# Expert stages of a three-layer block: w1 of the fourth expert loaded into x and h, and the w1 refills one expert ahead

### What is the reference?

```python
def expert_block(args):
    tok, e = args
    xr = xt[tok]
    return (jax.nn.silu(xr @ w1[e]) * (xr @ w3[e])) @ w2[e]

y = lax.map(expert_block, (row_tok.reshape(-1, MOE_ROW_BLOCK), blk_e)).reshape(-1, D)
w_row = jnp.where(row_ok, gate[pair], 0.0).astype(y.dtype)
out = jax.ops.segment_sum(y * w_row[:, None], seg, num_segments=N + 1)[:N]
```

### What was edited?

1. w1 of expert 3 is loaded in two halves to x (once `rows_ready` and `placed` say that x has been read) and to h (once all gathers are done). TensorE's pass over w1 of expert 3 reads these.
2. The slots of w1 are used otherwise: experts 0 to 2 as before, and expert n from 4 on uses slot (n-1) % 3. refill(k, off) now issues w1 of n+1, then w3(n), then w2(n-1). w1(4), w1(5) and w1(6) wait for w1_used >= n-2 of the n of their refill, that is 1, 2 and 3; w1(7) and all later ones wait for one count more than w1 of the same refill did: w1(n+1) for w1_used >= n-1. The waits of w3 and w2 are unchanged.
3. Refills address an expert by its number and not by pair and parity.

```diff
+    SPARE = 3
+    LOADS_W1 = tuple(1 + len(range(4 + slot, E, 3)) for slot in range(3))
...
+        self.w1_of, self.w3_of = (w.rearrange("e (p c) n -> e p c n", p=P) for w in (w1, w3))
+        self.w2_of = w2.rearrange("e (half p c) n -> e p half c n", half=2, p=P)
...
+    def load_spare(self, sp, half, place):
+        src = self.w1[self.SPARE % 2, self.SPARE // 2][:, half * 4:half * 4 + 4]
+        sp.dma_start(place.rearrange("p t n -> p (t n)").rearrange("p (c n) -> p c n", c=4), src).then_inc(self.spare_landed, 16)
...
+        sp.wait_ge(rows_ready, TILES)
+        sp.wait_ge(placed, 1)
+        experts.load_spare(sp, 0, x)
         sp.wait_ge(steps_ready, 1)
+        sp.wait_ge(gathered, len(GATHERS))
+        experts.load_spare(sp, 1, h)
         rounds = steps(sp)
         with sp.Fori(0, rounds) as r:
+            def refill_w1(k, off):
+
+                early = isinstance(k, int) and k == 0 and off <= experts.SPARE + 3
+                sp.wait_ge(w1_used, r * E + k * 6 + (off - 3 if early else off - 2))
+                experts.load_w1_of(sp, (off - 1) % 3, k * 6 + off)
+
+            def refill_w3(k, off):
+
+                sp.wait_ge(up_done, r * E + k * 6 + (off - 2))
+                experts.load_w3_of(sp, off % 3, k * 6 + off)
+
             def refill_down(k, off):
 
                 sp.wait_ge(down_done, r * E + k * 6 + (off - 2))
-                experts.load_down(sp, off % 3, off % 2, k * 3 + off // 2)
-
-            def refill_up(k, off):
-
-                slot, u, pair, done = off % 3, off % 2, k * 3 + off // 2, r * E + k * 6 + (off - 2)
-                sp.wait_ge(w1_used, done)
-                experts.load_w1(sp, slot, u, pair)
-                sp.wait_ge(up_done, done)
-                experts.load_w3(sp, slot, u, pair)
+                experts.load_down_of(sp, off % 3, k * 6 + off)
 
             def refill(k, off):
 
-                refill_up(k, off)
+                refill_w1(k, off + 1)
+                refill_w3(k, off)
                 if not (isinstance(k, int) and k * 6 + off == 3):
                     refill_down(k, off - 1)
 
@@ -223,11 +250,13 @@
             last = E // 6
             refill(last, 0)
             refill_down(last, 0)
-            refill_up(last, 1)
+            refill_w3(last, 1)
             refill_down(last, 1)
```

More of the change, by code:

```diff
@@ L89, in __init__ @@
         self.rt_landed = stage.sem("router_landed")
+        self.spare_landed = stage.sem("spare_landed")
         self.w1_landed, self.w3_landed, self.w2_landed = ([stage.sem(f"{w}_landed{u}") for u in range(3)]
@@ L101, in load_w3, with load_w1_of, load_w3_of, load_down_of @@
         sp.dma_start(self.slots[slot][1], self.w3[u, pair]).then_inc(self.w3_landed[slot], 16)
+    def load_spare(self, sp, half, place):
+        src = self.w1[self.SPARE % 2, self.SPARE // 2][:, half * 4:half * 4 + 4]
+        sp.dma_start(place.rearrange("p t n -> p (t n)").rearrange("p (c n) -> p c n", c=4), src).then_inc(self.spare_landed, 16)
+    def load_w1_of(self, sp, slot, e):
+        sp.dma_start(self.slots[slot][0], self.w1_of[e]).then_inc(self.w1_landed[slot], 16)
+    def load_w3_of(self, sp, slot, e):
+        sp.dma_start(self.slots[slot][1], self.w3_of[e]).then_inc(self.w3_landed[slot], 16)
+    def load_down_of(self, sp, slot, e):
+        sp.dma_start(self.slots[slot][2].rearrange("p (half c) n -> p half c n", half=2), self.w2_of[e]).then_inc(self.w2_landed[slot], 16)
     def load_up(self, sp, slot, u, pair):
@@ L290, in tensor, with up @@
             nc.tensor.matmul(XG[n % len(XG)], h[:, t, c * P:(c + 1) * P], sel[t], start=True, stop=True).then_inc(gathered, 1)
-        def up(w, out, landed, used, u, slot, nth):
-            pe.wait_ge(landed[slot], nth * 16)
+        spare = [part.rearrange("p t n -> p (t n)")[:, c * FF:(c + 1) * FF] for part in (x, h) for c in range(4)]
+        def up(w, out, landed, used, u, nth):
+            pe.wait_ge(landed, nth * 16)
             for c in range(DC):
@@ L297, in up, with up_first @@
                     m = nc.tensor.matmul(out[64 * half:64 * half + 64, :], xw[:, u, c, :],
-                                         w[:, c, half * HALF:(half + 1) * HALF],
+                                         w[c][:, half * HALF:(half + 1) * HALF],
                                          start=(c == 0), stop=(c == DC - 1), skip_group_check=True)
             m.then_inc(used, 1)
-        def up_first(e, u, slot, nth, fresh=False):
+        def up_first(e, u, place, fresh=False):
+            slot, nth = place
             pe.wait_ge(xw_ready, e + 1)
@@ L306, in up_first @@
                 pe.wait_ge(hm_ready, e - 1)
-            up(experts.slots[slot][0], H1[u], w1_landed, w1_used, u, slot, nth)
+            if slot is None:
+                up(spare, H1[u], experts.spare_landed, w1_used, u, nth)
+            else:
+                up([experts.slots[slot][0][:, c] for c in range(DC)], H1[u], w1_landed[slot], w1_used, u, nth)
         def up_second(u, slot, nth):
-            up(experts.slots[slot][1], H3[u], w3_landed, up_done, u, slot, nth)
+            up([experts.slots[slot][1][:, c] for c in range(DC)], H3[u], w3_landed[slot], up_done, u, nth)
         def turn(e):
@@ L359, in turn_of, with first_of @@
                 return off % 3, r * experts.LOADS[off % 3] + k * 2 + (off // 3 + 1)
+            def first_of(k, off):
+                if isinstance(k, int) and k * 6 + off == experts.SPARE:
+                    return None, r * 2 + 2
+                slot = off if isinstance(k, int) and k * 6 + off < experts.SPARE else (off - 1) % 3
+                nth = 1 if isinstance(k, int) and k * 6 + off < experts.SPARE else k * 2 + ((off + 2) // 3)
+                return slot, r * experts.LOADS_W1[slot] + nth
             def step(k, off):
@@ L366, in step @@
                 u, second = off % 2, isinstance(k, int) and k * 6 + off == 1
-                up_first(e, u, slot, nth, second)
+                up_first(e, u, first_of(k, off), second)
                 q = r * PAIRS + (k * 3 + off // 2)
@@ L377, in step @@
                 down(e - 1, *before, second)
-            up_first(base, 0, *turn_of(0, 0), True)
+            up_first(base, 0, first_of(0, 0), True)
             up_second(0, *turn_of(0, 0))
@@ L391, in tensor @@
             down(base + (E - 2), *turn_of(last, 0))
-            up_first(base + (E - 1), 1, *turn_of(last, 1))
+            up_first(base + (E - 1), 1, first_of(last, 1))
             up_second(1, *turn_of(last, 1))
```

### What does the profiler show before the change?

One profiled execution on the slowest core, in us unless ns is written; L12 is line 12 of the kernel. 1 busy time (PEld: TensorE's weight loads), 2 busy tenths in 40 slices (PEclk: granted clock), 3 DMA queues, 4 the chain that ended last, 5 costly groups with the idle time before them and its releaser, 6 DMA issues. The chain is left out here.

```text
span 2038.1 us, 28418 instructions
## 1 busy us (share of the span) xinstructions
PE 1897.1 (93%) x11286; PEld 982.1 (48%) x11286; DVE 544.3 (27%) x1266; ACT 362.1 (18%) x804; POOL 3.1 (0%) x7
## 2 busy tenths in 40 slices
PE   6999999988888999999989888999999999989887
PEld 3444555444444345555544444455545555544443
DVE  1344322211222324422221112324544211111112
ACT  2332200000000232300000000224323111111111
POOL 0000000000000000000000000000000000000000
PEclk9999999999999999999999999999999999999999
DMA  9979999999999985799999999742238999999997
GB/s 359 301 260 348 385 422 425 425 427 425 425 426 405 301 293 200 320 425 422 427 424 426 425 426 424 268 149 100 83 124 354 379 424 423 427 424 426 425 427 292
DMA packets 128832, 727.05 MB, mean 357 GB/s; under 512 B 19327, under 2 KB 25834, under 8 KB 79610
## 3 DMA queue, kind: packets, MB, share of 16 engines
q1 hardware_dynamic: 127464, 725.26, 88.1%
q10 hardware_dynamic: 1298, 0.78, 0.2%
HBM read 724.17 MB, written 1.84 MB: 356 GB/s over the span
## 5 line engine op out<-in xcount | busy, mean ns | idle before, releaser
L297 PE MATMUL psum<-arena,norm_w 128*64 128x256 f32 x6144 | 700.1, 381 | 52.1 <-DMA arena<-in_moe_w_dram 31.8
L297 PEld LDWEIGHTS psum<-arena,norm_w 128*64 128x64 f32 x6144 | 434.1, 137 | 316.8 <-issue 54.9
L328 PE MATMUL psum<-arena,hT 128*64 128x512 f32 x1536 | 349.6, 597 | 35.0 <-DMA arena<-in_moe_w_dram 21.2
L409 DVE TENSOR_TENSOR hT<-psum,arena 64x512 f32<-64x512 f32 x128 | 88.2, 689 | 520.9 <-PE psum L328 520.0
L328 PEld LDWEIGHTS psum<-arena,hT 128*64 128x64 f32 x1536 | 107.3, 137 | 243.8 <-issue 220.9
L501 ACT ACTIVATE hT<-psum 128x256 f32<-128x256 f32 x96 | 36.9, 384 | 1002.8 <-PE psum L297 1002.8
L348 PE MATMUL psum<-hT 128*128 128x512 f32 x384 | 177.6, 605 | 7.7 <-DVE hT L409 6.0
L2389 PE MATMUL psum<-arena,hT 128*128 128x512 f32 (+1 forms) x352 | 152.5, 582 | 0.5 <-DVE hT L2749 0.5
L348 PEld LDWEIGHTS psum<-hT 128*128 128x128 f32 x384 | 69.0, 189 | 97.9 <-issue 85.0
L762 DVE COPY hT<-psum 128x256 f32<-128x256 f32 x96 | 40.8, 425 | 261.8 <-PE psum L316 261.8
L2389 PEld LDWEIGHTS psum<-arena,hT 128*128 128x128 f32 x352 | 64.3, 190 | 67.1 <-issue 63.9
(11 more groups left out here) (434 smaller groups left out, 1175.9 us busy)
## 6 DMA issues: line engine op xcount, KB each, us to landing
arena<-in_moe_w_dram SPq DMA_DIRECT2D x192, 2048.0 KB, 36.2
arena<-in_w_gate_dram SPq DMA_DIRECT2D x32, 2048.0 KB, 33.7
arena<-in_w_up_dram SPq DMA_DIRECT2D x32, 2048.0 KB, 35.1
arena<-in_w_down_dram SPq DMA_DIRECT2D x32, 2048.0 KB, 31.1
arena<-in_ada_w_dram SPq DMA_DIRECT2D x24, 2048.0 KB, 15.5
arena<-in_w_in_dram SPq DMA_DIRECT2D x10, 2048.0 KB, 8.6
arena<-in_odd_w_in_dram SPq DMA_DIRECT2D x6, 2048.0 KB, 10.4
arena<-in_even_w_in_dram SPq DMA_DIRECT2D x4, 2048.0 KB, 20.6
```

Source lines behind the costliest of these rows:

```text
L297: m = nc.tensor.matmul(out[64 * half:64 * half + 64, :], xw[:, u, c, :], w[:, c, half * HALF:(half + 1) * HALF], start=(c == 0), stop=(c = ...
L328: m = nc.tensor.matmul(bank_Y[64 * half:64 * half + 64, :], hTs[:, k % 2, (k // 2) * 64:(k // 2) * 64 + 64], experts.slots[slot][2][:, k, ...
L409: return nc.vector.tensor_tensor(y[BLOCK * u:BLOCK * (u + 1), half, :], bank_Y[rows, :], gate2[rows, half * 512:half * 512 + 512], ALU.mult)
```

### What were the times without the change?

| | |
|---|---|
| median of 3 runs | 2039.4 us (2038.87 to 2043.81) |
| profiled execution, its own time | 2040.27 us |
| its span, first to last instruction | 2038.1 us |
| mean granted TensorE clock | 0.995 |
| TensorE (PE) busy | 1897.1 us, 93% |
| VectorE, ScalarE busy | 27%, 18% |
| read from HBM | 724.17 MB, 356 GB/s over the span |

### What happened to the run time?

Slower: a run takes 0.74% more time than it did.

| | before | after |
|---|---|---|
| median of the runs | 2039.1 us (4 runs, 2038.3 to 2043.8) | 2056.4 us (4 runs, 2052.8 to 2060.3) |
| ratio to before, 95% interval | 1 | 1.0074, 1.0047 to 1.0101 |
| span of the profiled execution | 2038.1 us | 2058.4 us |
| mean granted TensorE clock | 0.995 | 0.982 |

What follows compares the result with a forecast made beforehand. Expert stages were taken as a balanced ring of buffers between TensorE and DMA, ended by w2(29) and TensorE's tail. Gaps of 4.35 + 4.34 + 6.59 = +15.3 us, other parts 0, gave 2054.7 us from 2039.4; range 2047.5 to 2060.

Steps and rivals of the forecast that it cites:

- The restart does not move, and 83 loads stand between it and w2(29) in both kernels: First refill stays at 221.63; w2(29) is the 83rd load after it before and after, so the stage end gains 0.
- the early load: w1(3) into x and h fills the idle queue ahead of each stage's first refill; cost 0, gain at stage end 0.
- The gap: Mid-stage, w3 and w2 are held behind w1(7), so DMA engines run dry once per stage: 4.35, 4.34 and 6.59 us.
- The restart: First refill at each stage's start: issued at 221.63 in the first, first bytes 2.4 us later, at 224.0.
- no dry stretch at the start of the stages: Sign expected in the profile after: DMA engines no longer run dry between the prefetch and the first refill.
- The sizes: Added time per expert stage: 4.35, 4.34 and 6.59 us, together +15.3 us.
- The last wait: End of each stage: TensorE's last wait for a load is at w2(29)'s down pass, near 640 in the first stage.
- the tail behind: After w2(29) lands, TensorE has only its own work: 22.1 us to down 31, then a fixed tail.
- Faster: the idle gap is simply filled: Rival: stages end with their bytes, so 4.93 us come off three times, 2024.6 us; chance 0.06.
- No change: Rival: the count of 83 loads holds but no gap opens mid-stage; 2039.4 us, within 3; chance 0.08.
- Loads of a burst land together: Rival: w3(30) lands with w2(29), its pass falls behind the last wait, 3.5 us more per stage, 2065.2 us; chance 0.05.

Runs made afterwards that it cites:

- experiment 1: The change, but from expert 6 on w1(n+1) is issued behind w2(n-1), and w1(31) behind w2(30): 2027.6 us, ratio 0.9936 to the kernel before.
- Experiment 2: As experiment 1, but with w1(31) issued ahead of w3(30) and w2(29): 2045.0 us, ratio 1.0014 to the kernel before.
- experiment 7: As experiment 1, but both halves of w1(3) are issued only with the first refill: 2039.7 us, ratio 0.9996 to the kernel before.
- Experiment 6: The change, but refills in TensorE's release order for experts 6 to 11; from 12 on as in the change, w1(31) ahead: 2042.8 us, ratio 1.001.
- experiment 4: The change, but both halves of w1(3) are issued only with the first refill, ahead of w1(4): 2057.3 us, ratio 1.0085 to the kernel before.
- experiment 3: The change, but with w1(31) alone moved back behind w2(30): 2054.5 us, ratio 1.0071 to the kernel before.
- experiment 5: The change's order for experts 6 to 23 only, TensorE's release order from 24 on, w1(31) behind w2(30): 2041.0 us, ratio 0.9994 to the kernel before.
- the first four experiments: Experiment 1, Experiment 2, experiment 3 and experiment 4, timed beside the kernel before on the same chip; its median there was 2041.0 us.

### Why was the prediction right, point by point?

*The restart does not move, and 83 loads stand between it and w2(29) in both kernels.* Shown by experiments 1, 2 and 7: with no gap the early load brings 13.7 us where the count is 82, and nothing where it is 83.

*The gap.* The change's issue of w1(7) came 264.83 - 221.04 = 43.79 us after its first refill, as the rows of before said, with three issues in one burst. In the other two stages it was 43.82 and 45.96. The engines ran dry at 262.5 and were at 383 GB/s again from 267 on. It did not open a second time. Experiment 6 shows that it belongs to the first held burst while few loads are queued, and experiment 4 that it closes in the first stage when one more load is queued.

*The restart.* One reading under it was not right. The prediction has the first bytes of the first refill at 224.0, 2.4 us after the issue. In stretches of half a us, the trace of before shows 524 GB/s from 222.5 to 223.0, then 0, 98, and from 224.0 on 328 and 393. So 0.26 MB moved within 1.4 us of the issue, and only the full rate came at 224.0. The sum doesn't suffer: the restart at w1(7) runs through the same steps, 426 GB/s from 265.5 to 266.0, 66 and 98 in the next two and 360 from 267.0, so the delay drops out of the distance between the two. Of the signs, that of no dry stretch at the start of the stages came out in full only in the first one.

*The sizes.* 4.35, 4.34 and 6.59 us were forecast, 3.73, 4.97 and 6.58 measured. The split between the first two is off by 0.6 us each way, and the right total is in part luck: the two errors cancel. Their cause stays open; experiment 7, with the order of loads and the dry start of before, still differs from before by up to 0.4 us in a stage.

*The last wait.* The prediction said that the down pass near 640 waits, and that the tail behind is fixed. The passes over w3(29) and w2(29) in the three stages of the change:

```profile
618.97 5.22 PE L328 MATMUL psum<-arena,norm_w 128*64 128x256 f32 x32 [2.19 <-DMA arena<-in_moe_w_dram]
...
638.90 3.60 PE L363 MATMUL psum<-arena,hT 128*64 128x512 f32 x16
...
1257.65 3.67 PE L328 MATMUL psum<-arena,norm_w 128*64 128x256 f32 x32 [2.18 <-DMA arena<-in_moe_w_dram]
...
1277.52 3.65 PE L363 MATMUL psum<-arena,hT 128*64 128x512 f32 x16 [1.31 <-DMA arena<-in_moe_w_dram]
...
1999.47 3.67 PE L328 MATMUL psum<-arena,norm_w 128*64 128x256 f32 x32 [2.02 <-DMA arena<-in_w_up_dram]
...
2019.33 3.65 PE L363 MATMUL psum<-arena,hT 128*64 128x512 f32 x16 [1.31 <-DMA arena<-in_w_down_dram]
```

In the second and third stage it is as forecast: the last wait is for w2(29), and the tails of 22.1 and 21.9 us are those of before. In the first the down pass at 638.90 finds its load there, and the last wait is at 618.97 for w3(29). The pass behind that wait took 5.22 us at the lower clock instead of 3.67, which is more than the 1.31 us that TensorE would else have waited; the two passes lie 19.93 us apart, and 19.87 and 19.86 in the other stages. The sum did not suffer, since the gap delays both loads alike. But the picture of one last wait was too simple, and experiment 3, built on it, missed by 13 us.

*The rivals.* "Faster: the idle gap is simply filled" was a real possibility only for another order of refills; experiment 1 is that kernel. "No change" needs a gap that doesn't open or one that a saved load makes up for; experiments 6 and 5 are such kernels. "Loads of a burst land together" did not happen: that rival puts the pass over w3(30) behind the last wait, but in the second stage it starts at 1272.53 without a wait, ahead of w2(29) at 1277.52, and down passes still wait for 1.3 us at most. It was not tested by a run of its own.

*Outside the forecast.* The median is 1.7 us above the forecast, which the interval doesn't tell from zero. The forecast has no term for the clock; its effect is in the last section.

### What carries over to other kernels?

A buffer more at the front of a ring shortens it only if no load that isn't yet needed is put ahead of the one that the consumer waits for last: count the loads from the restart of the queue to that one, before and after. In a queue that issues in program order, an item that goes one ahead also waits one event longer, and holds back all behind it; put each refill where its release comes in the consumer's order, and check first the point where the queue is shortest. And before a load is moved, look for the second wait behind the last one: here it stood 1.2 us away, and moving one load for a hoped 4.93 us brought at most 1.4.

### What did the runs show of the hardware that was not expected?

In the profiled executions TensorE's granted clock fell inside the expert stages of the changed kernel, and nowhere inside those of the kernel before. In the kernel before, the waits of a pair of experts are three, of 1.3, 1.2 and 0.8 us. With w1 ahead they become two, of 2.0 to 2.3 us before a second up and 1.3 us before a down pass. Stretches ahead of and behind the wait at 618.97:

```profile
618.70:622.20 3.50, 3.23 (x16) 1.90 (x18) 0.00 (x0) 0.00 (x0) 0.00 (x0) 0.51 1.05 438
615.00:618.70 3.70, 1.79 (x16) 1.04 (x11) 0.42 (x1) 0.00 (x0) 0.00 (x0) 1.00 0.95 401
```

In the first the clock is 0.51, the lower of its two levels, and the pass takes 5.22 us instead of 3.67; in the 3.7 us ahead of it TensorE was busy for 1.79 us. There were twelve such up passes of 5.2 to 5.4 us, after waits of 2.2 and 2.3 us, but not after each: the pass at 1257.65 had waited for 2.18 us and took 3.67. In experiment 5 one came after 1.94 us, while the same pass of before had waited for 2.03 and took 3.67. So the length of the wait alone doesn't decide. The Trainium skill, "TensorE: Matmul & The Clock Gate", section "HAM oscillation — how this bites in real kernels", tells of matmuls that wait for DMA between tiles until the clock falls and the next tile starts slow; the trace agrees in kind, with 0.51 behind the wait of 2.19 us.

While TensorE is held by data most of this is hidden, since the pass only eats into the next wait, as at 638.90. Where TensorE isn't held, ahead of w1(7) in the third stage of experiment 5, it cost the full 1.7 us. Of the kernels with the late w1, experiments 1 and 7 show the short waits again and a mean clock of 0.993 and 0.994. Experiment 2, late but for w1(31), had 0.988: all three passes behind its waits of 4.75 us were slow. What it costs in the median I did not measure by itself. In the profiled execution of the change it accounts for part of what lies outside the stages: the last down pass takes 5.35 us at 2041.25, against 3.65 at 2022.51 before, and the first matmuls of the next mixer were slow as well:

```profile
675.81 7.55 PE L3787 MATMUL psum<-arena,hT 128*128 128x512 f32 x12 [1.18 <-DVE hT L4111]
```

That is 629 ns each, where the same group took 8.82 us for 20, 441 ns each, before. The executions of one kernel spread over 5 to 10 us (2036.7 to 2044.8 for the kernel before in the first four experiments), so single spans do not resolve less than that; the times of the stages, taken between two passes, agree far better.
